# Hybrid encoder layer on eight cores: the last tile of 512 tokens handled in two halves of 256

**Profile.** The page is one execution under the profiler, slowest core; times in us unless marked ns, Lnnn a source line. Parts: engine busy times, 40 slices in busy tenths (PEclk is TensorE's granted clock), DMA queues, the critical chain, the costliest instruction groups (busy, mean ns, idle before and its releaser), DMA issues.

```text
span 1671.9 us, 31620 instructions; the slowest of 8 cores (1662.2 to 1671.9 us)
## 1 busy us (share of the span) xinstructions
PE 1517.2 (91%) x10676; PEld 840.0 (50%) x10847; DVE 930.7 (56%) x1325; ACT 707.2 (42%) x1226; POOL 508.5 (30%) x517
## 2 busy tenths in 40 slices
PE   3877899899999999999999999999999999987991
PEld 1545645465445654465446654565446644552440
DVE  1746543676737665475737674576737663664112
ACT  1655332443524454354525453444535452543212
POOL 1112210242603432142604351153405250254034
PEclk9867799999999999999999999999999999997996
DMA  9997289954882267424962378325852367223531
GB/s 180 265 157 109 64 176 195 216 116 150 198 227 86 89 175 197 160 77 126 216 211 77 102 187 225 118 89 131 224 177 77 124 171 227 86 73 99 178 101 50
DMA packets 69339, 246.92 MB, mean 148 GB/s; under 512 B 9136, under 2 KB 9424, under 8 KB 68720
## 3 DMA queue, kind: packets, MB, share of 16 engines
q1 hardware_dynamic: 55040, 196.60, 37.8%
q0 software_dynamic: 13856, 47.76, 18.1%
q10 hardware_dynamic: 288, 0.52, 0.1%
HBM read 242.29 MB, written 39.87 MB: 169 GB/s over the span
## 4 chain that ended last, share of the span: by engine, by line
PE 80%; DVE 8%; issue 5%; ACT 3%; DMA 2%; POOL 1%; DVEq 0%; SPq 0%; ACTq 0%; POOLq 0%
PE bank L945 35%; PE bank L973 16%; PE bank L912 8%; PE bank L768 7%; DVE sb_hb L1477 2%; PE bank L758 2%; DMA sb_hb<-x 2%; DVE sb_hb L1473 1%; PE bank L824 1%; PE bank L839 1%; PE bank L828 1%; PE bank L860 1%; DMA sb_slot<-wp 1%; PE bank L776 1%; PE bank L789 1%
## 5 line engine op out<-in xcount | busy, mean ns | idle before, releaser
L945 PE MATMUL bank<-sb_hT,sb_slot 128*128 128x512 bf16 x2749 | 611.6, 381 | 25.6 <-ACT sb_hT L1174 13.8
L945 PEld LDWEIGHTS bank<-sb_hT,sb_slot 128*128 128x128 bf16 x2816 | 275.8, 98 | 356.8 <-issue 37.6
L973 PE MATMUL bank<-sb_act,sb_slot 128*128 128x512 bf16 x1348 | 315.6, 379 | 5.5 <-DVE sb_act L1499 2.4
L1499 DVE TENSOR_TENSOR sb_act<-sb_sgf,bank 128x512 bf16<-128x512 f32 x176 | 119.0, 684 | 332.3 <-PE bank L945 332.3
L1216 ACT ACTIVATE sb_sgf<-bank 128x512 f32<-128x512 f32 x176 | 104.8, 595 | 340.8 <-PE bank L945 340.8
L973 PEld LDWEIGHTS bank<-sb_act,sb_slot 128*128 128x128 bf16 x1408 | 134.5, 98 | 153.1 <-issue 8.4
L1321 DVE SCALAR_TENSOR_TENSOR sb_F<-sb_pre,sb_cf,sb_F 128x512 f32<-128x512 bf16 x192 | 194.0, 1015 | 19.7 <-ACT sb_F L1052 6.0
L768 PE MATMUL bank<-sb_xT,sb_slot 128*128 128x512 bf16 x677 | 157.1, 389 | 17.9 <-ACT sb_xT L994 15.5
L643 POOL TENSOR_SCALAR sb_rms<-sb_rss 128x2 f32<-128x2 f32 x33 | 6.3, 191 | 491.0 <-ACT sb_gn L1127 490.9
L912 PEld LDWEIGHTS bank<-sb_mix,sb_wout 128*128 128x128 bf16 x2112 | 126.4, 101 | 11.3 <-issue 6.8
L912 PE MATMUL bank<-sb_mix,sb_wout 128*128 128x128 bf16 x2112 | 129.9, 225 | 2.2 <-ACT sb_mix L1143 1.7
(11 more groups left out here) (243 smaller groups left out, 1940.9 us busy)
## 6 DMA issues: line engine op xcount, KB each, us to landing
sb_slot<-wscr SPq DMA_DIRECT2D x307, 512.0 KB, 4.4
sb_hb<-x SPq DMA_DIRECT2D x32, 512.0 KB, 11.0
y<-sb_hb POOLq DMA_DIRECT2D x32, 512.0 KB, 6.0
sb_slot<-wp POOLq DMA_DIRECT2D x29, 512.0 KB, 12.5
wscr<-sb_slot SPq DMA_DIRECT2D x29, 512.0 KB, 9.2
sb_xT<-x POOLq DMA_DIRECT2D x28, 256.0 KB, 9.6
wscr<-wp POOLq DMA_DIRECT2D x13, 512.0 KB, 9.2
sb_hb<-w_out SPq DMA_DIRECT2D x1, 2048.0 KB, 43.7
```

The lines of the kernel that those rows point to most:

```text
L945: m = e.matmul(pt, sl[:, kc, cols(jj)], hT[:, kc, :], start=kc == 0, stop=kc == 7)
L973: m = e.matmul(pt, slot_f[slot_of(t, w)][:, k, :], act_b[:, f, :], start=f == 0, stop=f == 21)
L1499: e.tensor_tensor(out=act_b[:, j, :], in0=sg[jj], in1=bank(BK[("gu", t, j, 1)]), op=ALU.mult).then_inc(EV[("gu", t, j, 1)][0], 1)
```

**Timings so far.**

- median of 3 runs: 1669.58 us (1667.61 to 1670.85)
- the profiled execution's own time: 1672.91 us
- its span (core 6, the slowest): 1671.9 us
- spans of all cores: 1662.2 to 1671.9 us
- busy share PE, DVE, ACT, POOL: 91%, 56%, 42%, 30%
- chain that ended last: PE 80%, DVE 8%, issue 5%, ACT 3%, DMA 2%, POOL 1%

**Computes.**

```python
def swiglu(h, w_gate, w_up, w_down):
    g = jnp.einsum('bld,df->blf', h, w_gate)
    u = jnp.einsum('bld,df->blf', h, w_up)
    return jnp.einsum('blf,fd->bld', jax.nn.silu(g) * u, w_down)

def trunk_layer(x, ...):        # d_model 1024, d_ff 2816, 4096 tokens for each core
    mix, ... = token_mixers(x, ...)          # state-space heads and windowed attention, one output projection
    h = layer_norm(DEEPNORM_ALPHA * x + mix, ln1_g, ln1_b)
    y = layer_norm(DEEPNORM_ALPHA * h + swiglu(h, w_gate, w_up, w_down), ln2_g, ln2_b)
    return y, ...
```

**Change tried.** For the last tile alone:

- Norm 1 is done in two halves of 256 tokens. The sums of half 0 (`sm` 0) are taken ahead of the `mt` of the last mixer block, and its eight chunks are normed before the last `oa`. Half 1 follows after the last block. Mean and root of a half share one bank.
- The first three gate/up items are done once for each half (`gh`), each with 256 tokens and two banks (both gate parts in one bank, both up parts in the other). TensorE has two of them ahead of the sums of half 1. Items 3 to 10 stay whole.
- The down projection is done twice over 256 tokens (`dh`): chunks 0 to 7 for half 0, and back from 7 to 0 for half 1. Four weight pieces are loaded a second time.
- Norm 2 is done in halves; that of half 0 stands between the down chunks of half 1. DVE instead of POOL adds the last chunk's sums. The subtractions and products of `n2` are all on DVE for half 0; for half 1 DVE has five chunks and POOL three. The stores go by the SP queue, 256 KB each.
- Attention weights and one state operand of the last tile's mixer lie in the input tile's memory, so that norm 1 can write `hT` earlier. The final state's output, and the norm 2 of the tile before, move behind the `gh` items. Some semaphores of the first weight copies are shared by more pieces.

```diff
+        def wide(t):
+
+            return xT if t == LAST else hT
+
+        def PT_of(t, g):
+            return wide(t)[:, 2 * g:2 * g + 2, :]
+
+        def xdte_of(t, par):
+            return wide(t)[:, 4 + par, :]
...
-            KEEP_OF[w] = (w if w < P_G else 40 + (w - P_D) // 3 if w >= P_D else 10 + i // 2 if not up else
+            KEEP_OF[w] = (w // 2 * 2 if w < P_KV else w if w < P_G else 40 + (w - P_D) // 6 if w >= P_D else 10 + i // 2 if not up else
...
-                return tail_of + last2[0] + last2[1] + [("sm", u, 0), ("sv", u, 0)] + n1
+                n1 = [("n1", u, 8 + c) for c in range(8)]
+                return tail_of + [("sm", u, 1), ("sv", u, 1)] + n1[:2] + [("gh", u, 0)] + n1[2:5] + [("gh", u, 1)] + \
+                    n1[5:] + [("gh", u, k) for k in range(2, 6)] + [("so", u, 0)] + last2[0] + last2[1]
...
+            whole = range(3 if t == NT else 0, 11 if t > 1 else 0)
...
+                if t == LAST:
+                    k = main.index(("mt", t, 3))
+                    main[k:k] = [("sm", t, 0), ("sv", t, 0)]
+                    last = [("n1", t, c) for c in range(8)]
...
+                norm = [[("tm", LAST, h), ("tv", LAST, h)] for h in range(2)]
+                for h in range(2):
+                    for c in range(8 * h, 8 * h + 8, 2):
+                        norm[h] += [("n2", LAST, c), ("n2", LAST, c + 1), ("n3", LAST, c), ("n3", LAST, c + 1)]
+                ORDER += [("dh", LAST, n) for n in range(8)]
+                ORDER += interleave([("dh", LAST, n) for n in range(8, 14)], norm[0], 1)
+                ORDER += [("dh", LAST, 14), ("dh", LAST, 15)] + norm[1]
+
+        ahead_of = ORDER.index(("sm", LAST, 1))
+        PE_ORDER = ORDER[:ahead_of] + [("gh", LAST, 0), ("gh", LAST, 1)] + [
+            item for item in ORDER[ahead_of:] if item not in (("gh", LAST, 0), ("gh", LAST, 1))]
...
+            return n if n < 8 else 15 - n
...
+            return t == LAST and i not in (9, 12, 15)
...
+        AGAIN = [(3, 10, 8), (2, 9, 9), (1, 8, 10), (0, 7, 10)]
...
+            for w, into, n in AGAIN:
+                k = slot_of(LAST, P_D + into)
+                e.wait_ge(pe_dh, no("dh", LAST, n))
+                e.dma_start(out=slots[k][:], in_=wscr[P_D + w]).then_inc(d_slot[k], 16)
...
+                elif st == "dh" and 0 < i % 8 < 7:
+                    h, c, m = i // 8, chunk_of(i), i % 8
+                    n = 14 * (t - 1) + 12 * h + 2 * (m - 1)
+                    y, hs = hb[t % 2][:, :, half(h)], half(h)
+                    e.wait_ge(*EV[("dh", t, i)])
+                    if i == 1:
+                        e.wait_ge(pool_n2, N2[(t - 1, 7)])
+                    fold(run[:, 0, hs], y[:, chunk_of(i - 1), :] if m == 1 else run[:, 0, hs], y[:, c, :], pool_run, n + 1)
+                    e.wait_ge(act_sq2, 8 * (t - 1 + h) + m + 1)
+                    fold(run[:, 1, hs], run[:, 1, hs], sq2[:, hs], pool_run, n + 2)
...
+                elif st == "sm" and t == LAST:
+                    last_os = no("os", t, 2 * i + 1)
+                    k = claim([2 + i], ("sm", t, i), 0)
+                    e.wait_ge(dve_sum1, last_os)
+                    e.wait_ge(pool_sq1, 3 * last_os)
+                    e.matmul(bank(k)[:, 0:256], mean_r, ss1[:, 0, half(i)].bitcast(F32R), start=True, stop=True)
+                    e.matmul(bank(k)[:, 256:512], mean_r, ss1[:, 1, half(i)].bitcast(F32R), start=True,
+                             stop=True).then_inc(pe_sm, 1)
...
+                elif st == "gh":
+                    h, i = i // 3, i % 3
+                    for up in range(2):
+                        piece_here(e, t, P_G + 2 * i + up)
+                    for up in range(2):
+                        sl = slot_k[slot_of(t, P_G + 2 * i + up)]
+                        pt = bank(claim([(0, 1, 4, 5, 6, 7)[rot["gh"] % 6]], ("gh", 3 * h + i, up)))
+                        rot["gh"] += 1
+                        for jj in range(2):
+                            for kc in range(8):
+                                if i == 0 and jj == 0 and up == 0:
+                                    e.wait_ge(act_n1, 8 * (t - 1 + h) + kc + 1)
+                                m = e.matmul(pt[:, half(jj)], sl[:, kc, cols(jj)], hT[:, kc, half(h)], start=kc == 0,
+                                             stop=kc == 7)
+                        m.then_inc(pe_gh, 1)
...
+                elif st == "dh":
+                    h, c = i // 8, chunk_of(i)
+                    if i == 0:
+                        e.wait_ge(*EV[("gu", t, 21, 1)])
+                    pt = bank(claim([i % 2], ("dh", t, i)))
+                    w0 = None
+                    for f in range(22):
+                        w, k = (22 * c + f) // 16, (22 * c + f) % 16
+                        if w != w0:
+                            down_here(e, i, w)
+                            w0 = w
+                        m = e.matmul(pt[:, 0:256], slot_f[down_slot(i, w)][:, k, :], act_b[:, f, half(h)], start=f == 0,
+                                     stop=f == 21)
+                    m.then_inc(pe_dh, 1)
...
+                elif st == "dh":
+                    c, hs = chunk_of(i), half(i // 8)
+                    h = hb[t % 2][:, c, hs]
+                    e.wait_ge(pe_dh, i + 1)
+                    e.scalar_tensor_tensor(out=h, in0=bank(BK[("dh", t, i)])[:, 0:256], scalar=ab1[:, c:c + 1], in1=h,
+                                           op0=ALU.add, op1=ALU.add).then_inc(EV[("dh", t, i)][0], 1)
+                    if i % 8 == 7:
+                        e.wait_ge(pe_tm, t - 1)
+                        e.wait_ge(*EV[("dh", t, i)])
+                        e.wait_ge(pool_run, 14 * (t - 1) + 12 * (i // 8 + 1))
+                        e.tensor_tensor(out=ss2[:, 0, hs].bitcast(F32R), in0=run[:, 0, hs], in1=h,
+                                        op=ALU.add).then_inc(dve_run, 1)
+                        e.wait_ge(act_sq2, 8 * (t + i // 8))
+                        e.tensor_tensor(out=ss2[:, 1, hs].bitcast(F32R), in0=run[:, 1, hs], in1=sq2[:, hs],
```

More of the change, by code:

```diff
@@ L160, in build, with half, var1_of @@
         xdt = [sb(f"xdt{i}", [128, 512], BF16) for i in range(2)]
-        PT = [hT[:, 2 * i:2 * i + 2, :] for i in range(2)]
-        xdte = [hT[:, 4 + i, :] for i in range(2)]
+        def wide(t):
[4 more added lines that the diff above has]
+            return wide(t)[:, 4 + par, :]
+        def half(h):
+            return slice(h * 256, (h + 1) * 256)
+        def var1_of(t, i):
+            if t == LAST:
+                return hbS[:].rearrange("p a b -> p (a b)")[:, half(i)]
+            return sq[:, 0:512 if t else 64]
         Btok = [sb(f"Btok{i}", [128, 256], BF16) for i in range(2)]
@@ L284, in build @@
         d_xs, d_ys = sem("d_xs"), sem("d_ys")
+        pe_gh, pe_dh, dve_run, d_yl = map(sem, ("pe_gh", "pe_dh", "dve_run", "d_yl"))
         act_x1, dve_x1 = sem("act_x1"), sem("dve_x1")
@@ L308, in mixer_slots @@
                         s_.append((st, tt, b if half is None else 2 * b + half))
-                        if st == "st" and (tt, b) in ((0, 0), (LAST, 3)):
+                        if st == "st" and tt == 0:
                             s_.append(("so", tt, 0))
@@ L396, in build @@
                     main = mixed + sum(between, []) + ahead
+                if t == LAST:
+                    k = main.index(("mt", t, 3))
+                    main[k:k] = [("sm", t, 0), ("sv", t, 0)]
+                    last = [("n1", t, c) for c in range(8)]
                 for item in main:
                     n = before_stage.get(item[0], 0)
+                    n = 2 if t == LAST and item[0] == "mt" else n
                     ORDER += queue[:n] + [item]
@@ L441, in build, with on_dve, on_dve_of @@
                 roots_before[(t, i)] = n
+        def on_dve(t, i):
+            return t == LAST and i not in (9, 12, 15)
+        def on_dve_of(h):
+            return [i for i in range(8 * h, 8 * h + 8) if on_dve(LAST, i)]
         N2, n = {}, [0, 0]
@@ L445, in build @@
             if st == "n2":
-                j = t == LAST and i % 2
-                n[j] += 2
-                N2[(t, i)] = n[j]
+                if on_dve(t, i):
+                    mine = on_dve_of(i // 8)
+                    k = mine.index(i)
+                    N2[(t, i)] = n[1] + (2 * k + 3 if k + 1 < len(mine) else 2 * k + 2)
+                    n[1] += 2 * len(mine) if k + 1 == len(mine) else 0
+                else:
+                    n[0] += 2
+                    N2[(t, i)] = n[0]
         LOADS, load_no = [], {}
@@ L509, in used, with down_here, down_slot @@
                 i, up = (w - P_G) // 2, (w - P_G) % 2
+                if t == LAST and i < 3:
+                    return pe_gh, 2 * no("gh", t, 3 + i) - 1 + up
                 return (pe_gus, 2 * i + 1 + up) if t == 1 else (pe_gu, 4 * no("gu", t, i) - 1 + up)
             c, i = ends_in(w)
+            if t == LAST:
+                return pe_dh, no("dh", t, c)
```

(36 more changed lines are left out.)

165 lines of the change are left out of this document (106 added, 59 removed).

**Effect.** About level: a run takes 0.37% less time than it did.

The changed kernel was faster by 0.37%: it took 1662.1, 1662.2 and 1663.5 us against a median of 1668.74 us for the kernel before (6 runs, 1666.6 to 1671.3); the ratio is 0.9963, with a 95% interval of 0.9949 to 0.9977. Three further executions of it, at 1690 to 1824 us, were in the slower state that programs on eight cores fall into whatever the kernel, and are not in the ratio. Forecast were 1638 us, so 31 us of gain, of which 6.5 came.

A forecast was written before the change was run, and what follows sets the result against it. The prediction saw the last tile bound by stages following each other, with TensorE waiting for norms. Gains of 12 us in front and 19 in the tail, none in the down projection, summed to 31: from 1669.6 to 1638 us, range 1629 to 1648.

The forecast's parts named there:

- 12 us in front of the last down projection: Last tile, last output projection to gate and up: half items of half 0 fill TensorE's gap; 12 us gained.
- 19 us behind it: After the last down projection: 36.1 us to the last landing becomes 17 us with half 0 hidden; 19 us gained.
- three half items of half 0 (10.5 us) fill the gap: Last tile, 1496.7 to 1520.1 us: three half items of 3.5 us each occupy TensorE while it waits for norms.
- the delay by half 0's chunks on DVE at 3 us: Last mixer's end: eight chunks, about 6 us of DVE, hold up the last block's addition by some 3 us.
- the lower level of the granted clock (1.2 GHz): Half items after the last output projection: clock may still be low for part of them; no separate size given.
- no gain: Last tile's down projection: same columns, 38.7 us, no gain; reloaded pieces have 7 us or more before use.
- forecast 38.7 for the whole: Last tile's down projection in halves: the same columns as before, 38.7 us.
- forecast 7: Tail, half 1 after down ends: about 7 us to the roots, two POOL additions less, rest on half the columns.
- forecast 10: Tail, roots to end: 5 us for eight half chunks, 5 us for last scaling, issue and landing.
- where 5 were put down: Tail, last half after its roots: eight half chunks on DVE and POOL take 5 us.
- The rival for the slower side, late weight pieces in the down projection: Pieces wanted every 1.75 us come late (+27 us), half items at low clock wait (+15): 1680 us; slower 0.03.

**Why the prediction was wrong, and where it was right.**

**Main cause.** The forecast was 31 us of gain, made of 12 us in front of the last down projection and 19 us behind it (1669.6 less 31 is 1638.6, given as 1638). Behind it the gain was 18.2 us. In front there was a loss of 4.6 us: halving norm 1 and the first gate and up items of the last tile cost time. With these left whole and only the tail in halves, the kernel took 1655.7 us, 0.71% less than the kernel before; the full change saved 0.37%. So the halved front cost 5.7 us (by the profiled executions 6.0). It is lost in two places:

- Some 4 us inside the last mixer, before its last output projection has ended. From the end of the last tile's first output projection to the end of its fourth it takes 46.2 us with the halved front and 41.4 without; 0.7 us of that is given back in the stretch ahead.
- 1.9 us from there to the down projection, 102.2 us with the halved front and 100.3 without. Here the reason is the order of the items in the engines' lists, not the half-width work: with three orders changed and no work added or removed (the norm chunks of half 0 mixed among the last down chunks of the tile before, those of half 1 in one run, the statistics of the tile before ahead of the sums of half 1), this stretch took 93.1 us and the kernel 1652.9 us, 0.91% less than before. So even then the front gave 7.7 us of the 12 in this stretch, and lost the 4 in the mixer.

**The step that failed: "three half items of half 0 (10.5 us) fill the gap".** The forecast set them against the gap between the last output projection and gate and up, and put the delay by half 0's chunks on DVE at 3 us. The gap did not fill: all gate and up work ran unbroken from 23.4 us after the projection on in the kernel before, and from 29.2 us on in the kernel after, with half 0's three half items then done. And the halved front was priced from that projection on only; the mixer ahead of it stood in the sum at nothing. Four things were missed:

- The change also leaves two parts instead of three of the down projection of the tile before ahead of each `mt` of the last mixer (a block's step in front of its output projection), and the forecast does not price it. TensorE then waits 1.6 us for ACT's `mix` and 0.3 to 0.5 us for ACT's attention weights, on all eight cores; on none in the kernel before or in the one with the tail alone in halves. On most cores 6 down matmuls (1.3 us) more lie in this stretch, 0.7 us of it moved out of the one ahead. The rest, up to 1.7 us, is clock (below). That the shorter supply of down matmuls causes the waits is likely, but no run changed it alone.
- The chunks of half 0 stand in DVE's list behind the last down chunk of the tile before. Their roots were ready at 1489.3 us, DVE waited for that down chunk with nothing to do, and began them at 1497.4. This is the line of DVE around it, core 3 of the kernel after, the idle time before each in brackets:

```profile
1491.99 0.75 DVE L1683 SCALAR_TENSOR_TENSOR sb_hb<-bank,sb_ab,sb_hb 128x512 f32<-128x512 f32 x1 [3.72 <-PE bank L1101]
...
1496.74 0.75 DVE L1683 SCALAR_TENSOR_TENSOR sb_hb<-bank,sb_ab,sb_hb 128x512 f32<-128x512 f32 x1 [4.00 <-PE bank L1101]
1497.41 0.41 DVE L1646 TENSOR_TENSOR sb_hb<-sb_hb,bank 128x256 f32<-128x256 f32 x1
...
1504.72 1.21 DVE L1616 SCALAR_TENSOR_TENSOR sb_hb<-sb_hb,bank 128x1024 f32<-128x1024 f32 x1
```

  Of DVE's 7.7 us of idle time 6.7 lie after the roots were there, nearly enough for all eight chunks (7.4 us). The last block's addition (L1616), ready at 1500.2 with the projection, came at 1504.7. With these chunks alone mixed among the down chunks, the stretch to the down projection shrank from 102.2 to 96.7 us.
- TensorE's list has two half items ahead of the sums of half 1. They were paced by the late chunks, so the sums came at 1513.1 us, though POOL had them at 1510.1.
- Behind those sums comes norm 1 of half 1, and half items of half 0 that stand ahead of the sums in TensorE's list can't cover it; the one behind them covers 3.7 us. The forecast set 10.5 us of work against 23.4 us of gap as if all of it lay inside the chain. And in the best order that was run, the first chunk of half 1 was ready 5.5 us after the sums, but TensorE began only 14 us after them: its next item needed a bank that the SiLU of the first half item frees, and that SiLU stood behind all eight chunks in ACT's list. That was a wait of 10.3 us. In the changed kernel the same wait is 3.7 us, with more for the chunks.

**Clock.** The forecast named the lower level of the granted clock (1.2 GHz) for part of the half items without a price of its own. Core 3, kernel after (us, busy time of PE, PEld, DVE, ACT, POOL, then PEclk, DMA share, GB/s):

```profile
1495.40:1511.00 15.60, 11.82 (x115) 9.01 (x114) 10.32 (x19) 5.76 (x10) 5.17 (x6) 0.89 0.14 48
...
1517.00:1529.40 12.40, 2.32 (x8) 0.71 (x7) 7.17 (x17) 6.53 (x12) 0.00 (x0) 0.70 0.00 0
1529.40:1541.00 11.60, 11.56 (x93) 9.77 (x93) 2.18 (x4) 2.18 (x4) 0.00 (x0) 0.87 0.60 194
```

At 256 columns 22 matmuls of a down chunk follow each other at 2.40 us (DVE's additions stand at 1610.61 and 1613.01), 0.109 us each, half of the 0.219 of 512 columns. 89 of them would take 9.7 us; they took 11.3 after the gap. So the clock costs 1.6 us here, and about as much for the 57 before (7.8 us instead of 6.2). The kernel before paid once, at the same place: 43 matmuls of 512 columns in 11.2 us, where 49 took 10.7 afterwards. The Trainium skill, page "TensorE: Matmul & The Clock Gate", section "Wait — 56ns, not 53.3ns?", gives the columns over 2.4 GHz plus 2.5 ns at the upper level; the estimate from it is 109 ns for 256 columns, and the trace agrees with its 0.109 us.

A second place was not foreseen. In the last mixer TensorE waits 2.1 us for the state, in both kernels, and behind that wait the clock fell on some cores and not on others. The same 11 down matmuls of the kernel after, core 0, then core 3, where the granted clock was 0.57 from 1484.5 to 1488.5 us, near the lower level of 0.5:

```profile
1480.50 2.55 PE L1101 MATMUL bank<-sb_act,sb_slot 128*128 128x512 bf16 x11
```

```profile
1485.12 3.94 PE L1101 MATMUL bank<-sb_act,sb_slot 128*128 128x512 bf16 x11
```

The stretch from the first to the fourth output projection of the last tile is 1.7 us longer on the cores where it fell: four of eight in the kernel before, five of eight after, one of eight with the tail alone in halves. Whether the change makes it more frequent is not shown, so of the 4 us lost in the mixer 1.7 may be chance.

**What the forecast left out: the sharing of semaphores.** The first copies of the weights signal through fewer semaphores than before, so that a slot is free only when six pieces are written instead of three. This was described and not priced. Put alone into the kernel before it made that kernel 0.27% slower, 4.5 us, and 3.8 us of it stand between the mixers of tiles 1 and 2, more than 1,100 us ahead of the stage that the change is about: POOL's longest wait for a slot's write grew from 14.4 to 18.5 us on core 0, and on five of eight cores TensorE got a wait of 3.0 to 6.4 us for a normed operand whose root stands behind that load in POOL's list.

**Down projection: "no gain", and it cost 2.3 us.** On none of the eight cores does TensorE wait for a transfer in this stretch, so the pieces were in time. But DVE's list holds the norm of half 0 between the additions of half 1: at 1632 to 1642 us DVE is busy for 9.7 of 10 us, and TensorE waits 1.2 us for additions that free a bank. The 352 half matmuls at 0.109 us take 38.4 us of the 40.4 (forecast 38.7 for the whole; the kernel before took 38.1); beside the 1.2 of waits and 0.3 of the statistics of half 0, half a microsecond stays unassigned.

**Tail: 19 us forecast, 18.2 measured.** Here the reading was right. Down ends at 1643.5 us, the roots are there at 1649.3 (5.8 us, forecast 7), and the end comes at 1661.0 (11.7 us, forecast 10). What came out dearer are the chunks: DVE's ten operations on the last half take 6.6 us (1649.4 to 1656.0), where 5 were put down. DVE's line in this stretch:

```profile
1634.24 0.41 DVE L1725 TENSOR_TENSOR sb_hb<-sb_hb,sb_run 128x256 f32<-128x256 f32 x1
1634.57 0.95 DVE L1729 TENSOR_TENSOR sb_hb<-sb_hb,sb_run 128x256 f32<-128x256 f32 x1
...
1653.23 0.94 DVE L1725 TENSOR_TENSOR sb_hb<-sb_hb,sb_run 128x256 f32<-128x256 f32 x1
1654.09 0.94 DVE L1729 TENSOR_TENSOR sb_hb<-sb_hb,sb_run 128x256 f32<-128x256 f32 x1
1654.96 0.41 DVE L1725 TENSOR_TENSOR sb_hb<-sb_hb,sb_run 128x256 f32<-128x256 f32 x1
```

The same operation takes 0.41 or 0.94 us. The long ones lie beside POOL's own operations, and from 1655 us on, when POOL has finished its last (at 1654.75), DVE is back at 0.41. The kernel before has the same two kinds at full width, here on core 6:

```profile
1650.95 0.69 DVE L1527 TENSOR_TENSOR sb_hb<-sb_hb,sb_run 128x512 f32<-128x512 f32 x1
...
1652.35 1.94 DVE L1527 TENSOR_TENSOR sb_hb<-sb_hb,sb_run 128x512 f32<-128x512 f32 x1
```

There it was 0.69 us alone and 1.56 to 1.94 beside POOL. So a half-width operation beside POOL takes about half of a full one beside POOL; what a price has to include is POOL's company, which more than doubles either. The Trainium skill, page "SBUF — State Buffer", section "Terms", has VectorE and GpSimd arbitrate for one pair of ports that an instruction holds to its end, so that the other waits; the trace agrees with this as far as the two durations go, and no run here took POOL's share away to test it.

**The sum, put right.** Of the 31 us: 12 in front became a loss of 4.6 (16.6 us short), the stretch with the semaphores took 4.6 (3.8 with their sharing alone, 0.8 stay unassigned), the down projection 2.3, and the tail gave 0.8 less. That is 24.3 us short, and 31 less 24.3 is the 6.7 us by which the stretches of the profiled executions, medians of eight cores, differ in sum; the measured times differ by 6.5. The range, 1629 to 1648 us, allowed for 10 us of error, though the front term alone rested on an overlap that had been assumed and not laid out engine by engine. The rival for the slower side, late weight pieces in the down projection, played no part.

**What to carry to other kernels.**

To split a stage in two so that one half covers the other's chain, write out each engine's list around the seam: an early half helps only where its items stand ahead of what the engine would otherwise wait for, and only work that stands behind the start of the other half's chain can hide that chain. Count the banks too: here the first item of the second half waited for one that was freed behind that chain. Price every line of a change, those far from its subject too: here a coarser sharing of semaphores near the kernel's start cost 4.5 us, where 6 were gained in all. Where a change has several parts, time them apart, since one may pay for the others' losses: the tail alone beat the whole change.

**What the runs showed of the hardware.**

- DVE's fp32 operation on two SBUF tiles took 0.41 us alone and 0.94 to 0.95 us beside POOL's work at 128x256, and 0.69 alone and 1.56 to 1.94 beside POOL's at 128x512.
- The half-width matmul cost no more per column than the full one: 0.109 us at 256 columns and 0.219 at 512, each with its own weight load.
- After a gap of 12 us with 2.3 us of matmuls, 89 matmuls of 256 columns took 11.3 us instead of 9.7, with a granted clock of 0.87 over the stretch.
- After a wait of 2.1 us in an otherwise busy stretch the granted clock fell on some cores and stayed up on others of the same execution: 11 matmuls of 512 columns then took 3.94 us (granted clock 0.57) instead of 2.55.
